# A third B gate in fp16 parts, and the layer norm's sums moved behind YB3 and YB7

### Which function is being tuned?

```python
h = rms_norm(x, norm1_g)
z = h @ w_in                       # a_val, a_gate, b_g, c_g, b_val, gates
u = a_val * sigmoid(a_gate)
u, new_a = causal_dwconv(u, st_a, dw_a)                    # 31 taps
u = silu(layer_norm(u + b_dw_a, ln_a_g, ln_a_b))
y_a = u @ w_a_out
v, new_b = causal_dwconv(c_g * b_val, st_b, dw_b)          # 3 taps
y_b = (b_g * v) @ w_b_out
g_a, g_b = split(sigmoid(gates + b_gate))
x = x + (g_a * y_a + g_b * y_b) @ w_o
h = rms_norm(x, norm2_g)
f_gate, f_val = split(h @ w_up)
f_gate, new_f = causal_dwconv(f_gate, st_f, dw_f)          # 3 taps
x = x + (silu(f_gate) * f_val) @ w_down
# at the end: rms_norm(x, final_g); also returned: the last rows of the three convolutions
```

### What was edited?

Three gates of B (GB5, GB6, GB7) are split units instead of two. The mean is taken ahead of YB4 instead of YB2, the variance after YB7 instead of ahead of YB6, and the spreading of the root comes behind GA1 instead of GA0. VectorE's order follows: merges 0 to 3, with the lowering of GA's pieces 0 and 1 among them, stand ahead of the centred tile; merges 4 and 5 and piece 2 ahead of the halving of the squares; merges 6 and 7 ahead of the root. ScalarE makes its convolution products beside a B gate ahead of the rounding of a piece. VectorE lowers two pieces of WO ahead of the YA merges and two between them. The feed-forward's third tap can go to GpSimd, but the list of those that do is empty.

```diff
-SPLIT_GB = 2
+SPLIT_GB = 3
-MEAN_AT_YB, VAR_AT_YB, SPREAD_AT = 2, 6, 0
+MEAN_AT_YB, VAR_AT_YB, SPREAD_AT = 4, 8, 1
+PRODUCTS_BEFORE_GB = 0
+WO_LOWERED_BEFORE_YA = 2
+WO_LOWERED_BESIDE_YA = [[], [], [], [], [], [2], [], [3]]
+MERGED_B_BEFORE_MEAN, MERGED_B_BEFORE_SQUARES, MERGED_B_BEFORE_VAR = 4, 6, 8
+GA_LOWERED_BESIDE = [[0], [], [], [1], [], [2], [], []]
+TAP_F_ON_POOL = []
...
                     unit(YB(m), lambda k: q_b[:, k, :], W_X2)
+                if VAR_AT_YB == KD:
+                    mean(sum_var, mean_of_a, W_X2, ADD_VAR)
...
                     merge_gate(GB(m), gates_b[:, m, :], KD + m)
+                    conv_a_products(PRODUCTS_BESIDE_GB)
                     if m < SPLIT_GB:
                         round_weights(GB_FIRST + m)
-                    conv_a_products(PRODUCTS_BESIDE_GB)
...
-                lower_ga(0)
-                merge_b(0)
+                for m in range(MERGED_B_BEFORE_MEAN):
+                    merge_b(m)
+                    for q in GA_LOWERED_BESIDE[m]:
+                        lower_ga(q)
                 dve.wait_ge(sums_done, MEAN_LN)
                 dve.tensor_tensor(centred[:, :, :], conv_a[:, :, 0:W_X2], across(sum_mean, KA),
                                   ALU.subtract).then_inc(centred_done, 1)
-                merge_b(1)
-                merge_b(2)
-                lower_ga(1)
-                merge_b(3)
+                for m in range(MERGED_B_BEFORE_MEAN, MERGED_B_BEFORE_SQUARES):
+                    merge_b(m)
+                    for q in GA_LOWERED_BESIDE[m]:
+                        lower_ga(q)
                 dve.wait_ge(sq_done, SQ_LN + 1)
                 halve(squares[:, 0:2, 0:W_X2], squares[:, 2:4, 0:W_X2], squares[:, 0:2, 0:W_X2])
                 dve.wait_ge(add_done, ADD_MEAN + 1)
                 halve(squares[:, 0, 0:W_X2], squares[:, 1, 0:W_X2], total[:, 0:W_X2])
-                merge_b(4)
-                lower_ga(2)
-                merge_b(5)
+                for m in range(MERGED_B_BEFORE_SQUARES, MERGED_B_BEFORE_VAR):
+                    merge_b(m)
+                    for q in GA_LOWERED_BESIDE[m]:
+                        lower_ga(q)
                 inverse_root(VAR_LN, sum_var, W_X2, LN_EPS, ROOT_LN)
-                merge_b(6)
-                merge_b(7)
+                for m in range(MERGED_B_BEFORE_VAR, KD):
+                    merge_b(m)
                 lower_ga(3)
...
-                for q in range(4):
+                for q in range(WO_LOWERED_BEFORE_YA):
                     lower_weights(WO_FIRST + q)
...
                     dve.tensor_tensor(merged[:, m, :], merged[:, m, :], gated_a[:, m % 2, :],
                                       ALU.add).then_inc(merged_done, 1)
+                    for q in WO_LOWERED_BESIDE_YA[m]:
+                        lower_weights(WO_FIRST + q)
```

More of the change, by code:

```diff
@@ L234 @@
 TAPS_BESIDE_FIRST_B, TAPS_BETWEEN_B = 2, 1
+PRODUCTS_BEFORE_GB = 0
[4 more added lines that the diff above has]
+TAP_F_ON_POOL = []
+TAPPED_BEFORE = lambda f: 2 * f - len([i for i in TAP_F_ON_POOL if i < f])
 TAPS_BEFORE_GB = 20
@@ L300, in build_program @@
         gated_a = sbuf("gated_a", [P, 2, W_X2])
+        last_products_f = gated_a[:, :, 0:W_OUT]
         x2 = sbuf("x2", [P, KD, W_F])
@@ L375, in build_program @@
         f_gate_done, tap_first, tap_f, silu_done = sem("f_gate_done"), sem("tap_first"), sem("tap_f"), sem("silu_done")
+        last_product_f, tap_f_pool = sem("last_product_f"), sem("tap_f_pool")
         kept_done = sem("kept_done")
@@ L508, in _ @@
                 inverse_root(ROOT_X2)
[L510 to L514, removed]
+                for f in range(KF):
+                    if f in TAP_F_ON_POOL:
+                        pool.wait_ge(f_gate_done, f + 1)
+                        pool.tensor_scalar(last_products_f[:, f % 2, :], f_gate[:, f, 2:2 + W_OUT],
+                                           col("dw_f", 2 * KF + f), None, ALU.mult).then_inc(last_product_f, 1)
+                        pool.wait_ge(last_product_f, TAP_F_ON_POOL.index(f) + 1)
+                        pool.wait_ge(tap_f, TAPPED_BEFORE(f) + 1)
+                        pool.tensor_tensor(f_conv[:, f % 2, :], f_conv[:, f % 2, :], last_products_f[:, f % 2, :],
+                                           ALU.add).then_inc(tap_f_pool, 1)
+                    if f:
+                        pool.wait_ge(act_hi_done, f)
+                        pool.tensor_tensor(act_lo[:, f - 1, :], f_act[:, (f - 1) % 2, :], act_hi[:, f - 1, :],
+                                           ALU.subtract).then_inc(act_lo_done, 1)
                 pool.wait_ge(f_gate_done, KF)
@@ L827, in round_ga @@
                             round_weights(GA_FIRST + q)
+                conv_a_products(PRODUCTS_BEFORE_GB)
                 for m in range(KD):
                     merge_gate(GB(m), gates_b[:, m, :], KD + m)
+                    conv_a_products(PRODUCTS_BESIDE_GB)
                     if m < SPLIT_GB:
                         round_weights(GB_FIRST + m)
-                    conv_a_products(PRODUCTS_BESIDE_GB)
                     if m >= KD - 2:
@@ L910, in _ @@
                         round_weights(q)
-                    act.wait_ge(tap_f, (TAPS_F - 1) * (f + 1))
+                    if f in TAP_F_ON_POOL:
+                        act.wait_ge(tap_f_pool, TAP_F_ON_POOL.index(f) + 1)
+                    else:
+                        act.wait_ge(tap_f, TAPPED_BEFORE(f + 1))
                     act.activation(f_silu[:, f % 2, :], f_conv[:, f % 2, :], ACT.Silu).then_inc(silu_done, 1)
@@ L1293, in _ @@
                     dve.wait_ge(tap_first, f + 1)
-                    dve.scalar_tensor_tensor(acc, g[:, 1:1 + W_OUT], col("dw_f", KF + f), acc,
+                    out = f_conv[:, f % 2, :] if f in TAP_F_ON_POOL else acc
+                    dve.scalar_tensor_tensor(out, g[:, 1:1 + W_OUT], col("dw_f", KF + f), acc,
                                              ALU.mult, ALU.add).then_inc(tap_f, 1)
@@ L1297, in _ @@
                         lower_weights(q)
-                    dve.wait_ge(tap_f, 2 * f + 1)
-                    dve.scalar_tensor_tensor(f_conv[:, f % 2, :], g[:, 2:2 + W_OUT], col("dw_f", 2 * KF + f), acc,
-                                             ALU.mult, ALU.add).then_inc(tap_f, 1)
+                    if f not in TAP_F_ON_POOL:
+                        dve.wait_ge(tap_f, TAPPED_BEFORE(f) + 1)
+                        dve.scalar_tensor_tensor(f_conv[:, f % 2, :], g[:, 2:2 + W_OUT], col("dw_f", 2 * KF + f), acc,
+                                                 ALU.mult, ALU.add).then_inc(tap_f, 1)
                 value(KF - 1)
```

### What does the profiler show before the change?

The page is one execution under the profiler, slowest core; times in us unless marked ns, Lnnn a source line. Parts: engine busy times, 40 slices in busy tenths (PEclk is TensorE's granted clock), DMA queues, the critical chain, the costliest instruction groups (busy, mean ns, idle before and its releaser), DMA issues.

```text
span 219.8 us, 7519 instructions; the slowest of 8 cores (216.5 to 219.8 us)
## 1 busy us (share of the span) xinstructions
PE 205.1 (93%) x2550; PEld 201.6 (92%) x2550; DVE 176.6 (80%) x410; ACT 145.6 (66%) x311; POOL 60.6 (28%) x108
## 2 busy tenths in 40 slices
PE   7999999999989989999999999999999998999930
PEld 7999899999979989999999999999999998999930
DVE  1448797999989786988479899999999996999221
ACT  4115969667756368537637879898898978995320
POOL 3013488986720200000010132222322340052200
PEclk9999999999999999999999999999999999999995
DMA  5999999999999999999999999999999999920003
GB/s 145 295 309 333 334 344 343 336 355 333 331 344 334 310 301 333 325 346 336 353 337 338 334 337 327 340 322 328 340 337 352 331 336 338 331 92 4 3 0 103
DMA packets 10261, 64.11 MB, mean 292 GB/s; under 512 B 1264, under 2 KB 1776, under 8 KB 2928
## 3 DMA queue, kind: packets, MB, share of 16 engines
q1 hardware_dynamic: 10224, 63.64, 86.3%
HBM read 62.89 MB, written 0.74 MB: 290 GB/s over the span
## 4 chain that ended last, share of the span: by engine, by line
PE 53%; DVE 13%; issue 12%; DMA 7%; ACT 6%; POOL 3%; SPq 2%; DVEq 1%; ACTq 0%; POOLq 0%
PE banks L572 13%; PE banks L567 13%; PE banks L568 13%; PE banks L548 12%; DMA w_ring<-weights 7%; DVE sums L1017 4%; ACT w_hi L736 3%; POOL conv_a L498 2%; DVE w_lo L979 2%; ACT tap_product L777 1%; SPq L446 1%; DVE conv_b L1123 1%; ACT sums L899 1%; PE sums L580 1%; DVE conv_a L1017 1%
## 5 line engine op out<-in xcount | busy, mean ns | idle before, releaser
L979 DVE SCALAR_TENSOR_TENSOR w_lo<-w_ring,w_hi 128x1024 f16<-128x1024 f32 x76 | 92.4, 1232 | 6.3 <-ACT w_hi L736 6.3
L736 ACT ACTIVATE w_hi<-w_ring 128x1024 f16<-128x1024 f32 x76 | 77.9, 1043 | 3.9 <-DMA w_ring<-weights 3.6
L567 PE MATMUL banks<-h_hi,w_hi 128*128 128x138 f16 (+2 forms) x432 | 58.4, 224 | 0.5 <-ACT w_hi L736 0.4
L568 PE MATMUL banks<-h_lo,w_hi 128*128 128x138 f16 (+2 forms) x432 | 58.4, 224 | 0.0
L567 PEld LDWEIGHTS banks<-h_hi,w_hi 128*128 128x128 f16 x432 | 42.2, 98 | 2.3 <-issue 2.2
L568 PEld LDWEIGHTS banks<-h_lo,w_hi 128*128 128x128 f16 x432 | 42.2, 98 | 0.2
L572 PE MATMUL banks<-h_hi,w_lo 128*128 128x138 f16 (+2 forms) x432 | 35.8, 224 | 0.7 <-issue 0.7
L548 PE MATMUL banks<-h_norm,w_ring 128*128 128x138 f32 (+2 forms) x288 | 35.5, 285 | 0.1
L548 PEld LDWEIGHTS banks<-h_norm,w_ring 128*128 128x128 f32 x288 | 34.9, 190 | 0.3 <-issue 0.3
L498 POOL TENSOR_TENSOR conv_a<-conv_a,tap_product 128x148 f32<-128x148 f32 x56 | 32.2, 593 | 9.1 <-ACT tap_product L777 6.1
L513 POOL TENSOR_TENSOR act_lo<-f_act,act_hi 128x138 f16<-128x138 f32 x21 | 16.5, 787 | 53.5 <-ACT act_hi L906 53.5
(11 more groups left out here) (125 smaller groups left out, 270.2 us busy)
## 6 DMA issues: line engine op xcount, KB each, us to landing
w_ring<-weights SPq DMA_DIRECT2D x57, 1024.0 KB, 13.3
w_ring<-w_quarters SPq DMA_DIRECT2D x4, 256.0 KB, 5.9
w_ring<-w_halves SPq DMA_DIRECT2D x2, 512.0 KB, 8.6
y_t<-merged SPq DMA_DIRECT2D x2, 207.0 KB, 2.9
g_and_x<-x_first SPq DMA_DIRECT2D x1, 340.0 KB, 3.0
g_and_x<-x_second SPq DMA_DIRECT2D x1, 336.0 KB, 4.1
par<-params SPq DMA_DIRECT2D x1, 295.0 KB, 9.9
states<-kept SPq DMA_DIRECT2D x1, 172.0 KB, 13.9
```

The costliest lines, as they stand in the source:

```text
L567: pe.matmul(bank(n, width), rounded, hi(k), start=k == 0, stop=False)
L568: pe.matmul(bank(n, width), rounded, lo(k), start=False, stop=False)
L736: act.activation(w_hi[:, q % PIECE_RING, :], raw_piece(q), ACT.Copy, scale=W_SCALE).then_inc(w_hi_done, 1)
L979: dve.scalar_tensor_tensor(w_lo[:, q % PIECE_RING, :], raw_piece(q), W_SCALE, w_hi[:, q % PIECE_RING, :], ALU.mult, ALU.subtract).then_inc ...
```

### What were the times without the change?

| what | us |
|---|---|
| time, median of 2 runs (219.32 to 220.34) | 219.83 |
| profiled execution, its own time | 221.28 |
| profiled execution, span of its slowest core (core 5; 216.5 to 219.8) | 219.8 |
| busy in the span: TensorE matmuls | 205.1 (93%) |
| busy: VectorE | 176.6 (80%) |
| busy: ScalarE | 145.6 (66%) |
| busy: GpSimd | 60.6 (28%) |

### What was predicted before the run?

TensorE was taken to set the pace from B's gates to A's last merge gate: about 0.8 us ahead after the first sum, nearly 2 us waiting at the second, about 1.2 us lost; 220.8 us, range 219.2 to 222.0.

### Did it help?

Run time went up by 0.66%.

The changed kernel took 221.57 us (median of 25 runs), the kernel before 220.24 us (24 runs, beside them). The ratio of the changed kernel to the one before is 1.0066, with a 95% interval of 1.0047 to 1.0085: slower by 1.3 us by the medians, by 1.0 to 1.9 us by the interval, and within 2%.

The account below looks back on a forecast made before the run.

Parts of the forecast that it names:

- Four merges and two lowerings delay the second total, and TensorE waits nearly 2 us for it: VectorE before the centred tile: about 3.1 us of work, squares' total near 73.4 us, TensorE through YB7 near 71.5 us.
- A gate in parts saves TensorE about 0.5 us: B gates on TensorE: a gate in parts takes 1.44 us to the next, a whole one about 2.0 us.
- The first sum's wait shrinks from 0.99 to about 0.6 us: Behind YB3: TensorE arrives at about 66.5 us, the first total at about 67.0 instead of 65.8 us.
- Short waits for the sums are all that TensorE loses in this stretch: B's gates to A's last merge gate: TensorE busy nearly without a break, longest wait for layer norm's sums 0.99 us.
- The wait costs its own length and no more: Before GA0: the wait of nearly 2 us was counted by its length alone, with GA0 beginning near 73.9 us.
- The moved WO pieces lie off TensorE's path: WO stage: moved WO pieces and earlier products were held to be off TensorE's path; no loss was counted.
- What is lost stays lost: From the second sum on: TensorE's loss of about 1.2 us stays to the end, being on the chain.
- the working's own 1.2 us: TensorE's forecast loss at the second sum, about 1.2 us, GA0 beginning near 73.9 instead of 72.7 us.

Follow-up runs that it names:

- the first four experiments: Four edits of the changed kernel, timed together on another chip: merge bounds put back 0.9927; all WO pieces ahead 0.9987; both 0.9974; third gate whole 0.9988.

### Why the forecast of a small loss came true

The main cause of the measured 1.33 us, as far as the traces show it, is VectorE's new order: four merges and two lowerings stand ahead of the centred tile, so the total of the squares comes late, and TensorE waits 1.89 to 2.05 us for it on every core, where it waited 0.26 us before. Part of that is paid for by the first sum's wait, which is gone; on four cores a lower clock behind the hole adds to it; and a second, smaller loss, 0.67 us on the mean, lies in the WO stage. With the sums left in their new places and only the merges' bounds put back, so that one merge and one lowering stand ahead of the centred tile, the second wait fell to 0.33 to 0.49 us, the clock stayed full, and TensorE's way from YB0 to the first feed-forward unit fell from 43.65 to 42.21 us, to what it was before (42.29), though the loss in the WO stage stayed. On the chip on which it was timed that kernel took 0.9927 of the time before (0.9891 to 0.9964).

Point by point:

- *Four merges and two lowerings delay the second total, and TensorE waits nearly 2 us for it.* Right: 1.89 to 2.05 us. VectorE took 3.3 us from the end of the first total to the centred tile, where 3.1 were forecast.
- *A gate in parts saves TensorE about 0.5 us.* This step failed. On five of eight cores GB5 waited 0.3 to 0.4 us for its lowered piece, which comes from the same VectorE, and took about as long as a whole gate (1.98 us on core 2). From the first split gate to YB0 it was 4.70 us on average, where 3 x 1.44 = 4.32 was counted; so the gain was about 0.15 us.
- *The first sum's wait shrinks from 0.99 to about 0.6 us.* It went to 0.14 us or less on every core. TensorE came later to YB4 than counted, as the gate had gained it little; what else helped was not traced. The 0.99 us were those of one core; the eight had 0.73 to 1.54.
- *Short waits for the sums are all that TensorE loses in this stretch.* Not so: in the kernel before it also had pauses of 0.42 to 1.52 us on four cores, put down to issue, each ahead of the same matmul, the last of GA2; one of these pauses, of 0.70 us, was on the very core from which the forecast was read. The changed kernel had none of them in GA2. What made them come and go was not tried.
- *The wait costs its own length and no more.* This step failed too. Behind the hole TensorE's granted clock fell on cores 0, 1, 2 and 7 (0.57 in a window of 4 us on core 0; full clock on core 4, with the same hole), and GA0 to YA0 took 13.66 to 13.93 us there against 12.46 on the four others: up to 1.47 us on top of 1.9. On core 2 GA0's matmuls of 138 columns stood 0.115 us apart instead of 0.06, 1.2 columns a ns, which is the lower of the clock's two levels, 1.2 instead of 2.4 GHz. The Trainium skill says the same of the levels, on its page "TensorE: Matmul & The Clock Gate", section "Part 1: The HAM clock gate": the array falls to 1.2 GHz when it has idled and returns to 2.4 GHz once it is busy. The trace agrees on these four cores: the clock was full until the hole, 0.50 behind it, and full again from 80 us.
- *The moved WO pieces lie off TensorE's path.* This step failed as well: the stretch from YA0 to the feed-forward grew from 19.07 to 19.74 us, of which a wait of 0.36 us for a merged part is seen behind the lowering of the third WO piece. With all four pieces put back ahead of the merges it was 19.61 us on the mean, on a chip where ScalarE waited 0.8 to 2.6 us for weights there on seven cores, but 19.09 and 19.11 us on two. At full clock the shortest such stretch is 19.07 to 19.10 us in the kernels with four pieces ahead and 19.59 us in those with two between the merges; by that the pieces alone cost about 0.5 us, an estimate.
- *What is lost stays lost.* Right in the main: TensorE's way from YB0 to the first feed-forward unit is 1.36 us longer, the mean span of the eight cores grew by 1.07 us (217.89 to 218.96), and the time by 1.33 us.

So 220.8 us was forecast and 221.57 measured, in the range. The direction and the main wait were foreseen; that the size came near is partly luck. On the mean of the cores TensorE was 0.82 us longer from YB0 to GA0, or 0.67 less the gate's gain, where 1.2 was counted: the gate gained little, but the first wait went away altogether. Then the low clock added 0.70 us and the WO stage 0.67, which were not forecast, while the changed kernel lacked pauses that had cost the one before 0.42 us. And the working's own 1.2 us on top of 219.83 make 221.0, not 220.8.

What stays open: the changed kernel and the one with the bounds put back were timed side by side only on a chip that grants 0.91 to 0.93 of the clock, where both take the time of the kernel before (1.0009 and 0.9983, with intervals that hold 1). At full clock the loss is shown by the traces and by two comparisons on different chips (1.0066 and 0.9927), and the second of these ratios can't simply be set against the first: on the second's chip the changed kernel with only the WO pieces put back kept the long wait and, on four cores, the low clock, its way from YB0 to the first feed-forward unit took 43.51 us, and its time was still 0.9987 (0.9955 to 1.002) of that before. There is no trace of the kernel before on that chip, so why is open. With the bounds put back as well, the kernel there took 0.9974 (0.9932 to 1.0016), which by time can't be told from 0.9987: of the 1.57 us that TensorE gained from YB0 to GA0 it lost 0.77 again behind YA0, where weights came late.

### What carries over to other kernels?

Moving a reduction later on the engine that waits can lose more than it gains if the engine that feeds it is given more work ahead of it: count the feeder's instructions in their order from one total to the next, with the durations of the rows. Price a hole in TensorE's work higher than its length, as the matmuls behind it may run at half the clock. And where the weights' queue is busy all along, time won in one stage may be waiting time for weights in the next, so judge a gain at the end of the following stage.

### What did the runs show of the hardware?

The same hole had two prices: of 16 cores with a hole of 1.87 to 2.05 us ahead of GA0 (two kernels at full clock) eight showed the low clock behind it; of 24 cores with 0.33 to 1.21 us at this place (three kernels) none did. Nor did the four cores of the kernel before with pauses of 0.42 to 1.52 us in GA2.

One chip granted 0.81 of TensorE's clock for stretches, on average 0.91 to 0.93 over the span, to every kernel timed there, and the kernel before took about 6% longer on it (233 instead of 220 us); in the profiles of the first comparison and of the first four experiments the cores were granted 0.98 to 1.00. The Trainium skill's page "TensorE: Matmul & The Clock Gate", section "Seeing it yourself", tells of a peak-current limit at 13/16 of the clock once three cores of a die run dense matmuls. 13/16 is the 0.81 of the windows; that it is this limit no run shows, and the same kernels on eight cores ran without it in the other profiles. At that clock the delay of VectorE made no difference in time that could be measured (ratios 1.0009 and 0.9978, where it was 1.0066 at full clock).
